# A two-stream decoder kernel: Silu moved behind the return to channels, squares summed on VectorE before one matmul, the sample sums of a request in one pair of matmuls, and other turns

**Trace summary.** How to read it: one execution, slowest core, us unless ns; L and a number is a source line. 1 busy time by engine, 2 the same in 40 slices (tenths; PEclk the granted TensorE clock), 3 DMA queues, 4 the chain that set the end, 5 groups by cost and what they waited for, 6 DMA issues and landing times.

```text
span 2023.4 us, 41715 instructions; the slowest of 8 cores (2007.6 to 2023.4 us)
## 1 busy us (share of the span) xinstructions
PE 1840.2 (91%) x14744; PEld 1205.6 (60%) x14744; DVE 872.7 (43%) x1989; ACT 1005.5 (50%) x1975; POOL 220.6 (11%) x421
## 2 busy tenths in 40 slices
PE   5999899789899989999779999989999987999993
PEld 2565567555577766767556566656656755556661
DVE  2130667855342142077755521142126786543203
ACT  3222567786533331268787621341146888772121
POOL 1110111101212111011100010001110110000100
PEclk9999999879899989999989999999999998999996
DMA  9795978905999899659835466375764872544612
GB/s 184 135 155 93 153 115 145 149 12 95 184 153 172 148 184 175 115 83 164 146 60 112 88 98 109 64 168 96 123 113 69 148 131 44 86 82 76 111 34 71
DMA packets 78073, 234.92 MB, mean 116 GB/s; under 512 B 8080, under 2 KB 25360, under 8 KB 77456
## 3 DMA queue, kind: packets, MB, share of 16 engines
q0 software_dynamic: 60048, 208.53, 62.8%
q1 hardware_dynamic: 17824, 23.71, 4.0%
HBM read 428.78 MB, written 13.38 MB: 219 GB/s over the span
## 4 chain that ended last, share of the span: by engine, by line
PE 77%; DMA 6%; DVE 6%; ACT 6%; issue 4%; SPq 0%; DVEq 0%; ACTq 0%; POOL 0%; POOLq 0%
PE ps L413 47%; PE ps L467 15%; PE ps L563 5%; DMA TX_b<-x_in 3%; DMA ring<-taps 3%; PE ps L530 2%; PE ps L435 1%; PE ps L428 1%; ACT L189 1%; DMA ring<-wgu 1%; PE ps L422 1%; PE ps L517 1%; PE ps L506 1%; DVE x_a L1030 1%; DVE yg_a L1028 1%
## 5 line engine op out<-in xcount | busy, mean ns | idle before, releaser
L413 PE MATMUL ps<-yg_a,ring 128*128 128x384 bf16 x2976 | 515.9, 332 | 8.7 <-ACT Cp_a L792 7.4
L413 PE MATMUL ps<-yg_b,ring 128*128 128x384 bf16 (+1 forms) x2976 | 449.6, 309 | 2.5 <-ACT TX_a L839 2.2
L413 PEld LDWEIGHTS ps<-yg_a,ring 128*128 128x128 bf16 x2976 | 294.6, 99 | 207.7 <-issue 20.6
L413 PEld LDWEIGHTS ps<-yg_b,ring 128*128 128x128 bf16 x2976 | 289.5, 98 | 144.0 <-issue 3.4
L1040 DVE TENSOR_TENSOR big_b<-Cp_b,ps 128x384 bf16<-128x384 f32 (+1 forms) x132 | 66.5, 508 | 306.5 <-PE ps L413 241.3
L189 ACT ACT_TABLE_LOAD x141 | 180.9, 1283 | 3.5 <-PEq L225 1.1
L792 ACT ACTIVATE Cp_b<-ps 128x384 f32<-128x384 f32 (+1 forms) x132 | 59.4, 455 | 244.1 <-PE ps L413 217.4
L467 PE MATMUL ps<-big_a,ring 128*128 128x384 bf16 x1056 | 179.6, 326 | 0.0
L792 ACT ACTIVATE Cp_a<-ps 128x384 f32<-128x384 f32 x132 | 63.4, 490 | 201.2 <-PE ps L413 170.9
L467 PE MATMUL ps<-big_b,ring 128*128 128x384 bf16 (+1 forms) x1056 | 161.3, 308 | 0.0
L1040 DVE TENSOR_TENSOR big_a<-Cp_a,ps 128x384 bf16<-128x384 f32 x132 | 71.0, 551 | 195.7 <-PE ps L413 146.7
(11 more groups left out here) (269 smaller groups left out, 2485.4 us busy)
## 6 DMA issues: line engine op xcount, KB each, us to landing
ring<-wgu POOLq DMA_DIRECT2D x132, 512.0 KB, 11.1
ring<-wd POOLq DMA_DIRECT2D x66, 512.0 KB, 9.0
ring<-win POOLq DMA_DIRECT2D x48, 512.0 KB, 9.5
ring<-taps POOLq DMA_DIRECT2D x48, 512.0 KB, 8.5
ring<-wout POOLq DMA_DIRECT2D x24, 512.0 KB, 11.2
ring<-kTs POOLq DMA_DIRECT2D x16, 512.0 KB, 9.9
ring<-vs POOLq DMA_DIRECT2D x16, 512.0 KB, 10.6
ring<-taps POOLq DMA_DIRECT2D x24, 256.0 KB, 6.5
```

The costliest lines, as they stand in the source:

```text
L413: ins = pe.matmul(out, l, m, start=(k == 0), stop=(k == n - 1))
```

**Old kernel.**

| | before |
|---|---|
| time, median of 3 runs (lowest to highest) | 2019.74 us (2019.08 to 2023.34) |
| span of the profiled execution, slowest core | 2023.4 us |
| spans of the 8 cores | 2007.6 to 2023.4 us |
| TensorE matmul (PE) busy | 1840.2 us, 91% |
| ScalarE (ACT) busy | 1005.5 us, 50% |
| VectorE (DVE) busy | 872.7 us, 43% |
| table loads on ScalarE | 141, 180.9 us |
| mean granted TensorE clock, slowest core | 0.952 |

**Task.**

```python
def layernorm(x, g, b):
    xf = x.astype(jnp.float32)
    xc = xf - jnp.mean(xf, axis=-1, keepdims=True)
    y = xc * lax.rsqrt(jnp.mean(xc * xc, axis=-1, keepdims=True) + EPS)
    return (y * g.astype(jnp.float32) + b.astype(jnp.float32)).astype(x.dtype)
...
    y_conf = jax.nn.silu(layernorm(c, p['conf_ln_g'], p['conf_ln_b']))
    out = jnp.concatenate([y_lru, y_conf], axis=-1) @ p['w_out']
...
    x = x + FFN_RES * rmsnorm(swiglu(rmsnorm(x, p['g_ff1_pre']), p['ff1_w_gate'], p['ff1_w_up'], p['ff1_w_down']), p['g_ff1_post'])
    mix, new_conv4, new_h, new_conv31 = token_mixer(rmsnorm(x, p['g_mix_pre']), conv4_buf, lru_h0, conv31_buf, p)
    x = x + rmsnorm(mix, p['g_mix_post'])
    x = x + rmsnorm(memory_attention(rmsnorm(x, p['g_mem_pre']), mem_k, mem_v, p['w_q'], p['w_o']), p['g_mem_post'])
    x = x + FFN_RES * rmsnorm(swiglu(rmsnorm(x, p['g_ff2_pre']), p['ff2_w_gate'], p['ff2_w_up'], p['ff2_w_down']), p['g_ff2_post'])
```

**Change tried.**

1. Silu: before, ScalarE applied scale, bias and Silu to each chunk in the phase layout, in four instructions with per-group constants, into the buffers Gp; TensorE brought it back; ScalarE (odd chunks) and VectorE (even chunks) copied it to SBUF. Now VectorE's normalising multiply writes Gp itself in bf16, TensorE brings it back, and ScalarE applies scale, bias and Silu in one instruction from PSUM into SBUF, for all chunks.
2. Sums of squares behind a sub-layer: before, the squares went as bf16 through two halves of one tile into 8 matmuls with ones. Now they are written in f32 into three tiles, VectorE adds them up in 7 additions, the last into a bf16 tile, and one matmul with ones follows. Groups of matmuls of the next chunk no longer have one such matmul between them.
3. Sample requests: the four pairs of matmuls with ones (8 columns each) become one pair over 32 columns.
4. The strings of turns and of banks are others for all engines (not shown).

```diff
@@ -89,8 +92,8 @@
 BACKW = 131
 
 VEC_NAMES = ["g_ff1_pre", "g_ff1_post", "g_mix_pre", "g_mix_post", "g_mem_pre", "g_mem_kv", "g_mem_post",
-             "g_ff2_pre", "g_ff2_post", "lru_conv_b", "lru_b_a", "lru_b_x", "lru_lambda"]
-PHASED = ["conf_conv_b", "conf_ln_g", "conf_ln_b"]
+             "g_ff2_pre", "g_ff2_post", "lru_conv_b", "lru_b_a", "lru_b_x", "lru_lambda", "conf_ln_g", "conf_ln_b"]
+PHASED = ["conf_conv_b"]
 VI = {n: i for i, n in enumerate(VEC_NAMES)}
 NV = len(VEC_NAMES)
 TAGS = ("f0", "mx", "at", "f1")
@@ -244,7 +247,7 @@
     wv_d = din("wv", [2, 128, 4096])
     sel_d = din("sel", [128, 4 * SELW])
     back_d = din("back", [128, 4 * BACKW])
-    phased_d = din("phased", [128, 3 * 32])
+    phased_d = din("phased", [128, 32])
     memT_d = din("memT", [128, 8 * NMEM])
     zs_d = din("zs_state", [128, 8 * NREQ * 3])
     h0_d = din("h0_state", [128, 8 * NREQ])
@@ -289,7 +292,7 @@
             g.csum = sb("csum_" + sid, [128, W], F32)
             g.qsum = sb("qsum_" + sid, [128, W], F32)
             g.sd = sb("sd_" + sid, [128, W], F32)
-            g.roll = g.sd[:].bitcast(BF16).rearrange("p (i n) -> p i n", i=2)
+            g.ysq = [g.csum] + [(g.sd, g.qsum)[(d - 1) % 2] for d in range(1, 8)]
             g.xcb = sb("xcb_" + sid, [128, W], BF16)
             g.Gp = [sb("Gp%d_%s" % (i, sid), [128, 4, J], BF16) for i in range(2)]
             g.Y = [sb("Y%d_%s" % (i, sid), [128, 4, 8 + J], BF16) for i in range(2)]
@@ -320,7 +323,7 @@
         sel = sb("sel_sb", [128, 4, SELW], BF16)
         back = sb("back_sb", [128, 4, BACKW], BF16)
         alike = sb("alike", [128, 128], BF16)
-        phased = sb("phased_sb", [128, 3, 8, 4], F32)
+        phased = sb("phased_sb", [128, 1, 8, 4], F32)
         wlru = sb("wlru_sb", [128, 8, 2, 128], BF16)
         kT_p = sb("kT_p", [128, 8, NMEM], BF16)
         v_p = sb("v_p", [128, 2, D], BF16)
@@ -422,11 +425,10 @@
                     ins = pe.matmul(ps[g.stat][:, :n], ones[:, :], g.hT[:, d, :n], start=(d == 0), stop=(d == 7))
                 ins.then_inc(*pe_norm.up("sum", si, tag, g.sid))
 
-            def postsum(si, tag, g, d):
+            def postsum(si, tag, g):
                 n = n_out(g.sid, si, tag)
-                pe.wait_ge(*act_norm("ysq", si, tag, g.sid, d))
-                pe.matmul(ps[g.stat][:, :n], ones[:, :], g.roll[:, d % 2, :n], start=(d == 0), stop=(d == 7)).then_inc(
-                    *pe_norm.up("ysum", si, tag, g.sid, d))
+                pe.wait_ge(*dve_norm("yadd", si, tag, g.sid, 7))
+                pe.matmul(ps[g.stat][:, :n], ones[:, :], g.xcb[:, :n], start=True, stop=True).then_inc(*pe_norm.up("ysum", si, tag, g.sid))
 
             def h_group(si, tag, g, out, w, n, first_use):
                 if first_use:
@@ -467,10 +469,8 @@
                             ins = pe.matmul(b[:, :n], *pairs[k], start=(k == 0), stop=(k == NFC - 1))
                     ins.then_inc(*pe_norm.up("y", si, tag, sid, d))
                     slabs.done(pe, [(si, tag, "wd", i) for i in wd_slabs(d)], pe_norm, "y", si, tag, sid, d)
-                    if d:
-                        postsum(si, tag, g, d - 1)
-                yield
-                postsum(si, tag, g, 7)
+                yield
+                postsum(si, tag, g)
 
             def mix_front(si, g, c):
                 sid = g.sid
@@ -559,7 +559,7 @@
                 b = ps[bank_of["y", si, "mx", sid, d]]
                 for k in range(8 * half, 8 * half + 8):
                     if d == 0 and k >= 8:
-                        pe.wait_ge(*(act_mix if k % 2 else dve_mix)("conf", si, sid, k - 8))
+                        pe.wait_ge(*act_mix("conf", si, sid, k - 8))
                     ins = pe.matmul(b[:, :n], sv[:, k, :], g.big[:, k, :n], start=(k == 0), stop=(k == 15))
                 if half:
                     ins.then_inc(*pe_norm.up("y", si, "mx", sid, d))
@@ -596,8 +596,8 @@
                     out_half(si, g, d, 0)
                 for d in range(8):
                     yield
-                    b = bank(("conf", si, sid, d), act_mix if d % 2 else dve_mix, "conf", si, sid, d)
-                    pe.wait_ge(*act_mix("silu", si, sid, d))
+                    b = bank(("conf", si, sid, d), act_mix, "conf", si, sid, d)
+                    pe.wait_ge(*dve_mix("t", si, sid, d))
                     for p in range(4):
                         ins = group(phases(b[:, :n])[:, p, :], [(back[:, p, 3 - f:131 - f], g.Gp[d % 2][:, f, :jn]) for f in range(4)])
                     ins.then_inc(*pe_mix.up("back", si, sid, d))
@@ -607,10 +607,8 @@
                         out_half(si, g, d, 0)
                     yield
                     out_half(si, g, d, 1)
-                    if d:
-                        postsum(si, "mx", g, d - 1)
-                yield
-                postsum(si, "mx", g, 7)
+                yield
+                postsum(si, "mx", g)
 
             def attention(si, g):
                 sid = g.sid
@@ -649,10 +647,8 @@
                     b = bank(("y", si, "at", sid, d), act_norm, "yg", si, "at", sid, d)
                     group(b[:, :n], [(sv[:, k, :], g.big[:, 8 + k, :n]) for k in range(8)]).then_inc(*pe_norm.up("y", si, "at", sid, d))
                     slabs.done(pe, [(si, "at", "wo", d // 2)], pe_norm, "y", si, "at", sid, d)
-                    if d:
-                        postsum(si, "at", g, d - 1)
-                yield
-                postsum(si, "at", g, 7)
+                yield
+                postsum(si, "at", g)
 
             def head_out(si, g, h, pr):
                 sid = g.sid
@@ -720,8 +716,9 @@
                     b = bank(("os", q), dve_att, "os", q)
                     pts = PTs[q % 2]
                     pe.wait_ge(*act_att("pts", q))
+                    ptv = pts[:, :].rearrange("p (h m t) -> p h m t", h=4, m=2)
+                    group(b[:, 64:96].rearrange("p (h t) -> p h t", t=8), [(ones[:, :], ptv[:, :, mc, :]) for mc in range(2)])
                     for h in range(4):
-                        group(b[:, 64 + 8 * h:72 + 8 * h], [(ones[:, :], pts[:, (h * 2 + mc) * 8:(h * 2 + mc) * 8 + 8]) for mc in range(2)])
                         for dch in range(2):
                             ch = 2 * h + dch
                             ins = group(b[:, 8 * ch:8 * ch + 8], [(vv[:, mc, ch * 128:(ch + 1) * 128], pts[:, (h * 2 + mc) * 8:(h * 2 + mc) * 8 + 8])
@@ -770,13 +767,15 @@
                     yield
                     act.wait_ge(*pe_norm("y", si, tag, sid, d))
                     src = ps[bank_of["y", si, tag, sid, d]][:, :n]
-                    if d >= 2:
-                        act.wait_ge(*pe_norm("ysum", si, tag, sid, d - 2))
-                    act.activation(out=g.roll[:, d % 2, :n], in_=src, func=AF.Square).then_inc(*act_norm.up("ysq", si, tag, sid, d))
+                    if d == 0 and (si, tag, sid) == (0, "f0", "a"):
+                        act.wait_ge(*dve_mem("h"))
+                    if d >= 3:
+                        act.wait_ge(*dve_norm("yadd", si, tag, sid, d - 2))
+                    act.activation(out=g.ysq[d][:, :n], in_=src, func=AF.Square).then_inc(*act_norm.up("ysq", si, tag, sid, d))
                     act.activation(out=g.yg[:, d, :n], in_=src, func=AF.Copy, scale=gain(d)).then_inc(*act_norm.up("yg", si, tag, sid, d))
                 yield
                 tables(LOGEXP)
-                act.wait_ge(*pe_norm("ysum", si, tag, sid, 7))
+                act.wait_ge(*pe_norm("ysum", si, tag, sid))
                 rstd_of("yrstd", si, tag, g, ps[g.stat][:, :n], n, 1.0 / D)
 
             def ffn(si, tag, g):
@@ -880,22 +879,12 @@
                 tables(LOGEXP)
                 act.wait_ge(*dve_mix("var", si, sid))
                 rstd_of("lnrstd", si, "ln", g, g.qsum[:, :jn], jn, 1.0)
-                for d in range(10):
-                    if d < 8:
-                        yield
-                        tables(SILU)
-                        act.wait_ge(*dve_mix("t", si, sid, d))
-                        if d >= 2:
-                            act.wait_ge(*pe_mix("back", si, sid, d - 2))
-                        for f in range(4):
-                            ins = act.activation(out=g.Gp[d % 2][:, f, :jn], in_=groups(g.c[d][:, :n])[:, f, :], func=AF.Silu,
-                                                 bias=phased[:, 2, d, f:f + 1], scale=phased[:, 1, d, f:f + 1])
-                        ins.then_inc(*act_mix.up("silu", si, sid, d))
-                    if d >= 3 and d % 2:
-                        yield
-                        act.wait_ge(*pe_mix("back", si, sid, d - 2))
-                        act.activation(out=by_phase(g.big[:, 6 + d, :n]), in_=phases(ps[bank_of["conf", si, sid, d - 2]][:, :n]), func=AF.Copy).then_inc(
-                            *act_mix.up("conf", si, sid, d - 2))
+                for d in range(8):
+                    yield
+                    tables(SILU)
+                    act.wait_ge(*pe_mix("back", si, sid, d))
```

(63 more changed lines are left out.)

**Outcome.**

| | before | after |
|---|---|---|
| time, median | 2021.54 us (4 runs) | 1960.52 us (4 runs) |
| span, slowest core of the profiled execution | 2023.4 us | 1958.8 us |
| TensorE busy / not busy in the span | 1840.2 / 183.2 us | 1790.9 / 167.9 us |
| VectorE busy, ScalarE busy | 872.7, 1005.5 us | 946.0, 968.8 us |
| mean granted TensorE clock | 0.952 | 0.977 |

A forecast was written before the change was run, and what follows sets the result against it. The prediction took TensorE to bound the kernel. Sums 27, their waits 5, sample sums 5 and Silu 18 us, less 10 us for additions and slab waits, made 45 us gained: 1975 us, range 1950 to 2000 us.

The forecast's parts named there:

- TensorE bounds the kernel, so matmul time and waits that go count nearly in full: Whole kernel: TensorE, busy 91% of the span, sets the time; VectorE or ScalarE work counts only where TensorE waits.
- the way to a slower kernel: Fixed order: 24 sums and the other stream each wait 2.5 us, 60 us, giving about 2043 us; slower by over 0.2%: 0.08.
- 27 us for 168 sums of squares, at 0.170 us each: Sums of squares on TensorE: 140 removed matmuls at 384 columns save 23.8 us, 28 at 256 columns save 3.2 us.
- 5 us for the waits at the sums: TensorE's 9.7 us of waits at the sums mostly go, but 24 sums stand behind a VectorE addition; 5 us gained.
- 18 us for the moved Silu: Return to channels: of TensorE's 31.7 us of waits for the Silu in the phase layout, 18 us go.
- 5 us for the sample sums: Sample sums on TensorE: 128 matmuls drop to 32, saving at most 8 us, counted as 5 us.
- 10 us off for additions on VectorE and meetings with slabs: 168 VectorE additions, 92 us more there, may hold up the other stream, and TensorE meets slab waits sooner; 10 us lost.

**Why the prediction was right, and where it was wrong.**

The main cause of the measured 61 us is neither the removed work nor the new order alone, but both together. With the new work in the old turns the kernel took 1.0005 times the time of before (interval 0.9994 to 1.0016); with the old work in the new turns 1.0049 (1.0032 to 1.0066), of which some is owed to copies packed together in that run (13.1 us of waits); with both 0.9697. The new work takes 28 us off TensorE's busy time (1840.2 us before, 1812.0 us with the new work in the old turns), but it makes the chain behind each sub-layer output longer: square, addition, one matmul, where there was square and matmul. The new order lets other work stand in that chain. The run that shows it moved nothing but 22 sums in the kernel after, from one to eleven turns (mostly two) behind their last output to right behind it: 0.9899 instead of 0.9697, 41 us lost, with 42.8 us of waits at the sums instead of 5.9.

The waits came together with slower matmuls. The kernel after and the new work in the old turns run the same 14480 matmuls, and their profiled spans differ by 59.6 us: 38.5 us of that is TensorE's idle time, and 21.1 us is busy time (1812.0 against 1790.9), at a mean granted clock of 0.952 against 0.977. In the run with the 22 sums moved it is 33.3 us of idle and 12.3 us of busy time, at 0.969. So about a third of what the order is worth here comes as shorter busy time for the same matmuls.

- **"TensorE bounds the kernel, so matmul time and waits that go count nearly in full": this step failed.** TensorE was busy for 91% of the span, but it waits in a fixed order, and in the old order the 28 us taken away came back as 23.2 us more idle time, with no gain in the kernel. What decides is the wait that the longer chain makes. The time predicted, 1975 us in 1950 to 2000, held the measured 1960.5 us, and in part by luck: the order was put down only as a risk, of 10 us in the sum and as the way to a slower kernel, and was in fact what the gain hung on, and the clock had no term.
- **27 us for 168 sums of squares, at 0.170 us each: right in the new turns.** Putting seven matmuls per output back, without waits, added 28.0 us of TensorE busy time and 21 us to the kernel (ratio 0.9800, interval 0.9755 to 0.9846); putting the whole old scheme back added 26 us (0.9825, 0.9767 to 0.9883). The price of a matmul in a dense stream, not the 0.326 us of its record, was the right one: in the chain that ended last of the kernel before, 22 matmuls of 384 columns take 3.58 us, 0.163 us each.

```profile
1935.64 3.58 PE ps L467 x22
```

  The Trainium skill, in "TensorE: Matmul & The Clock Gate", section "Wait — 56ns, not 53.3ns?", gives N / 2.4 GHz + 2.5 ns for back-to-back matmuls at the upper clock. For 384 columns that makes an estimate of 162.5 ns; the trace agrees.
- **5 us for the waits at the sums.** The waits went from 9.7 to 5.9 us, so the size was near, but only by the order: in the old turns the same sums waited 28.7 us. The way to a slower kernel that the prediction named, about 2.5 us of wait at each of the 24 sums or 60 us, happened there at half its size: 16 of them waited, up to 3.4 us.
- **18 us for the moved Silu: right for the wait, mis-sized for the kernel.** In the new turns TensorE's wait there went from 31.7 to 13.2 us, by 18.5 where 18 were forecast. What that is worth is no one number. Alone in the old turns the move gained 6 us (ratio 0.9969, interval 0.9949 to 0.9990), as 19.1 us of the wait only moved to VectorE. Taken out of the kernel after it cost 52 us (0.9956, 0.9940 to 0.9973), since in the new turns stream b waits for the old Silu too (32.5 us, and 1.2 us before). 13.5 us of waits in that run are for copies packed into turns that the strings had left, so 52 us is an upper bound. And there is the clock, for which the prediction had no term: the return matmuls of stream a fell from 31.6 to 20.9 us busy at an unchanged count. In the first mixer of before they ran at a granted clock of 0.50 for 15 us.
- **5 us for the sample sums.** Their busy time fell by 7.3 us, from 10.6 to 3.3. They were not run by themselves, so what they are worth in the kernel is not shown.
- **10 us off for additions on VectorE and meetings with slabs: not seen in the new turns, as far as the intervals tell.** VectorE's busy time rose by 73 us without making TensorE wait much: the seven matmuls put back next to the additions cost as much as the whole old scheme put back without them, within intervals of 9 and 12 us to either side. TensorE's waits for transfers were 11.0 us before and 12.3 us after. What the additions cost in the old turns stands in the 28.7 us above.
- **No term for head and end.** In the new turns TensorE waits 18.3 us more in the first 200 us, as it sums stream b's squares, for which the tokens are still on the way, before stream a's first matmuls; and the end behind the last matmul is 16.6 us shorter, as stream a is done before b. They nearly cancel, which is why the sum did not show that they were missing. That the end is worth its time was tried: in the old turns, with each sum two turns later, ending stream a first cut 10.2 us of tail and 11 us of the kernel. The head was read from the traces and not tried.

What stays open: which other turns of the new order carry the rest. Two turns of other work pulled ahead of each sum in the old order took the wait at the sums from 28.7 to 7.6 us, and yet the kernel became 16 us slower (1.0083, interval 1.0054 to 1.0111): the waits at the next sub-layer's sum of squares rose from 27.4 to 51.8 us, those for the normed input from 6.6 to 11.0, and TensorE was busy for 9.8 us more with the same matmuls. So a late place of the sum is needed for two thirds of the gain and, in the old order, is not enough for any of it; the streams must also lie so that one has enough work for the other's whole way from its last output to its next input. I argue that from the waits; no run shows how much of the new order is needed for it. The old-turns runs also depend on where I put the 168 additions, and another placing might gain something.

**What to carry to other kernels.**

Where engines run fixed orders, time the new work in the old order and the old work in the new order before either is given the credit: here neither gained anything by itself (1.0005 and 1.0049) and together they gained 3%. When work is taken off the bounding engine by lengthening a dependent chain, ask what that engine does during the chain, up to the stream's next input and not just to the next wait; a wait moved is not a wait removed. The Trainium skill, in "Perfetto Trace Analysis", section "Optimization Strategy", says to find the gaps on the bounding engine and make their dependencies start sooner or finish faster; here the gap at the sum, found that way, was real (28.7 us), and closing it by itself, by two turns of other work, left the kernel 16 us slower.

**What the runs showed of the hardware.**

- One ScalarE instruction that reads 384 columns from PSUM and writes bf16 at every fourth element took 1.19 us with Silu (below) and 1.02 us with Copy before, while the contiguous squares of 384 columns take 0.49 us. The one Silu behind the return is thus cheaper than four (4 x 0.452 us) and a copy, but not by a factor of four.

```profile
L886 ACT ACTIVATE big_a<-ps,vecs_sb 128x384 bf16<-128x384 f32 x24 | 25.8, 1194 | 4.1 <-PE ps L416 3.9
```

- A thin stream of small matmuls ran at the lower clock level: with TensorE busy 3.4 to 3.8 us of 5 behind 5 idle us, the granted clock stayed at 0.50 for 15 us in the first mixer of before. The mean granted clock (each on the slowest core) was 0.952 before, 0.952 with the new work in the old turns and 0.948 with its sums two turns later; it was 0.977 after, 0.969 with 22 of its sums moved up and 0.962 with the old Silu put back. Neither the amount of work nor TensorE's idle time alone orders these: 183.2 idle us went with 0.952 before, and 201.2, with the 22 sums moved up, with 0.969. What else does is open.
